# Half-visit gates: a fourth weight slot, Silu in one operation, the scaling split and the builds of sums moved

## The edit

Five things are changed in the gate part. A fourth raw weight slot (`w_extra`, in the space of the finished low halves of h) joins the ring from the third unit of visit 8 to three units before the end of the gates, so that loads go further ahead; stores and loads of partial sums keep their place relative to the units. ScalarE computes Silu in one operation in place of a Sigmoid on ScalarE and a product on VectorE (in the last visit on GpSimd). The two halves of a visit's scaling stand in two units in place of one. The builds stand elsewhere: the end of the last group's normalisation goes behind one more low half, the first two builds start one unit later, a build can be cut into its addition and the rest, and the builds round the switch from the first half to the second are spread over visits 7 and 8. The eighth `x_tmp` lies elsewhere, to make room for the slot.

```diff
+EXTRA = RAW
+EXTRA_FROM, EXTRA_TO = CH_GATE + NGV * GPV + 2, CH_MEM - 3
+def raw_slots():
+    ring, last, loads, table = list(range(RAW)), {}, [0] * (RAW + 1), []
+    for n in range(CH_OUT):
+        if n == EXTRA_FROM:
+            ring.insert(0, EXTRA)
+            last[EXTRA] = EXTRA_FROM - 3
+        slot = ring.pop(0)
+        if slot == EXTRA and n >= EXTRA_TO:
+            slot = ring.pop(0)
+        ring.append(slot)
+        loads[slot] += 1
+        table.append((slot, loads[slot], last.get(slot)))
+        last[slot] = n
+    return table, loads
...
             def load_late(n):
-                if n - RAW < CH_GATE:
-                    sp.wait_ge(hi_ready, n - (RAW - 1))
-                    sp.wait_ge(lo_ready, n - (RAW - 1))
-                else:
-                    sp.wait_ge(w_used, n - (RAW - 1))
+                before = RAW_SLOTS[n][2]
+                if is_gate(before):
+                    sp.wait_ge(w_used, before + 1)
+                else:
+                    sp.wait_ge(hi_ready, before + 1)
+                    sp.wait_ge(lo_ready, before + 1)
...
-                    a.activation(g_sigs[:, 2 * half:2 * half + 2, :], gate_y(visit)[:, 2 * half:2 * half + 2, :], ACT.Sigmoid
-                                 ).then_inc(g_sig_ready, 1)
+                a.activation(g_sigs[:, 2 * half:2 * half + 2, :], gate_y(visit)[:, 2 * half:2 * half + 2, :], ACT.Silu
+                             ).then_inc(g_done, 1)
...
-                a.activation(g_sig[:, q % 2, :], gy[:, q, :], ACT.Sigmoid).then_inc(g_sig_ready, 1)
+                a.activation(gy[:, q, :], gy[:, q, :], ACT.Silu).then_inc(g_done, 1)
...
-                if visit > NGV and i == 1:
-                    gate_sigmoids(visit - 1)
+                late = visit == NGV + 1
+                if visit > NGV and i in (1 + late, 2 + late):
+                    gate_silu(visit - 1, i - 1 - late)
...
-            def gate_times(visit):
-
-                y = gate_y(visit)
-                for half in range(2):
-                    both = slice(2 * half, 2 * half + 2)
-                    dve.wait_ge(g_sig_ready, 2 * (visit - NGV) + half + 1)
-                    v.tensor_tensor(g_sigs[:, both, :], g_sigs[:, both, :], y[:, both, :], ALU.mult).then_inc(g_done, 1)
...
-                if n == CH_GATE:
-                    for step in todo[1:]:
+                if n in (CH_GATE, CH_GATE + 1):
+                    for step in todo[1:4] if n == CH_GATE else todo[4:]:
                         step()
-                if visit == 0 and i in (1, 2):
-                    build(i - 1)
-                if visit == 0 and i == 3:
-                    sums_low(0)
+                if visit == 0 and i >= 2:
+                    build(i - 2)
                 if visit == 1:
                     if i == 0:
+                        sums_low(0)
                         sums_low(1)
                     elif i == 1:
                         turn_low(0)
-                        build(2)
+                        build_add(2)
                     elif i == 2:
                         turn_low(1)
+                        build_rest(2)
+                    else:
                         sums_low(2)
-                    else:
                         turn_low(2)
...
-                if visit == NGV - 1 and i in (1, 2):
-                    build(3 + i)
+                if visit == NGV - 1 and i == 1:
+                    build(4)
+                if visit == NGV - 1 and i == 2:
+                    build_add(5)
                 if visit == NGV:
-                    if i < 2:
-                        build(6 + i)
+                    if i == 0:
+                        build_rest(5)
+                        sums_low(4)
+                    elif i == 1:
+                        build(6)
+                        turn_low(4)
                     elif i == 2:
-                        sums_low(4)
+                        build_add(7)
                         sums_low(5)
+                        turn_low(5)
                     else:
-                        turn_low(4)
-                        turn_low(5)
+                        build_rest(7)
                         sums_low(6)
...
-                if visit > NGV and i == 0:
-                    gate_scales(visit - 1)
-                if visit > NGV and i == 2:
-                    gate_times(visit - 1)
+                late = visit == NGV + 1
+                if visit > NGV and i in (late, 1 + late):
+                    gate_scale(visit - 1, i - late)
```

More of the change, by code:

```diff
@@ L72 @@
 G_BUILDS = (("sums", 0), ("sums", 1), ("turn", 0), ("turn", 1), ("sums", 2), ("turn", 2), ("sums", 3), ("turn", 3),
-            ("sums", 4), ("sums", 5), ("turn", 4), ("turn", 5), ("sums", 6), ("turn", 6), ("sums", 7), ("turn", 7))
+            ("sums", 4), ("turn", 4), ("sums", 5), ("turn", 5), ("sums", 6), ("turn", 6), ("sums", 7), ("turn", 7))
 NPAIR = KT // 2
@@ L86 @@
 SPLIT = 2
+EXTRA = RAW
[14 more added lines that the diff above has]
+    return table, loads
+RAW_SLOTS, RAW_LOADS = raw_slots()
 def wait(e, sem, value):
@@ L238, in layer @@
         gy = at("gy", [P, 4, HALF], F32, gy_at)
-        g_sig = at("g_sig", [P, 2, HALF], F32, gy_at + 8192)
         g_part = at("g_part", [P, 3, HALF], F32, gy_at + 8192)
-        x_tmp_at = (gy_at, WLO, gy_at, gy_at, R1, R1 + 8192, R1 + 16384, R1 + 24576)
+        x_tmp_at = (gy_at, WLO, gy_at, gy_at, R1, R1 + 8192, R1 + 16384, R0)
         x_tmps = {where: at(f"x_tmp{i}", [P, 2, SEQ], F32, where) for i, where in enumerate(dict.fromkeys(x_tmp_at))}
@@ L249, in layer @@
         w_rlo = at("w_rlo", [P, RAW, 1024], F32R, WRAW)
+        w_extra = at("w_extra", [P, 1024], F32, R1 + 28672)
+        w_extra_lo = at("w_extra_lo", [P, 1024], F32R, R1 + 28672)
         gs_at = (RS, RS + 12288, RS + 24576, WLO)
@@ L370, in layer @@
         summed, p1_kept, drained = sem("summed"), sem("p1_kept"), sem("drained")
-        g_y, g_sig_ready, g_done = sem("g_y"), sem("g_sig_ready"), sem("g_done")
+        g_y, g_done = sem("g_y"), sem("g_done")
         g_stored = [sem(f"g_stored{q}") for q in range(4)]
@@ L500, in z_landed, with raw, raw_low, raw_landed @@
         def z_landed(c):
-            return 16 * (len(range(c % ZRING, CH_OUT, RAW)) + c // ZRING + 1)
+            return 16 * (RAW_LOADS[c % ZRING] + c // ZRING + 1)
+        def raw(n):
+            slot = RAW_SLOTS[n][0]
+            return w_raw[:, slot, :] if slot < RAW else w_extra[:]
+        def raw_low(n):
+            slot = RAW_SLOTS[n][0]
+            return w_rlo[:, slot, :] if slot < RAW else w_extra_lo[:]
+        def raw_landed(n):
+            slot, loads, _ = RAW_SLOTS[n]
+            return (w_loaded[slot], 16 * loads) if slot < RAW else (w0_loaded, 16 * (loads + 1))
         def xq_in(visit):
@@ L536, in load_late @@
             def load_late(n):
-                if n - RAW < CH_GATE:
-                    sp.wait_ge(hi_ready, n - (RAW - 1))
-                    sp.wait_ge(lo_ready, n - (RAW - 1))
-                else:
-                    sp.wait_ge(w_used, n - (RAW - 1))
+                before = RAW_SLOTS[n][2]
+                if is_gate(before):
+                    sp.wait_ge(w_used, before + 1)
+                else:
+                    sp.wait_ge(hi_ready, before + 1)
+                    sp.wait_ge(lo_ready, before + 1)
+                landed, _ = raw_landed(n)
                 if is_gate(n):
-                    sp.dma_start(w_raw[:, n % RAW, P:5 * P], io["w_gate"][gate_unit(n)[0] % NGV * NPAIR + gate_pair(n)]
-                                 ).then_inc(w_loaded[n % RAW], 16)
+                    sp.dma_start(raw(n)[:, P:5 * P], io["w_gate"][gate_unit(n)[0] % NGV * NPAIR + gate_pair(n)]
+                                 ).then_inc(landed, 16)
                 else:
-                    sp.dma_start(w_raw[:, n % RAW, :], io["w"][n - NHV * GPV]).then_inc(w_loaded[n % RAW], 16)
+                    sp.dma_start(raw(n), io["w"][n - NHV * GPV]).then_inc(landed, 16)
             def gate_half(a, visit, half):
@@ L604, in _ @@
                 load_w(n, n % RAW)
-            for n in range(CH_GATE, CH_MEM + RAW):
+            beside = CH_GATE - 2
+            for n in range(CH_GATE, CH_OUT):
                 if n == CH_GATE + RAW:
@@ L609, in _ @@
                 load_late(n)
[L610 to L624, removed]
+                while beside < min(RAW_SLOTS[n][2] + 1, CH_MEM + 1):
+                    beside += 1
+                    visit, i = gate_unit(beside)
+                    if i < 2 and 1 <= visit <= NGV:
+                        for q in ((0, 1), (2, 3))[i] if visit <= 2 else ((3, 0), (1, 2))[i]:
+                            store_partial(visit - 1, q)
+                    if i in (1, 2) and NGV <= visit < NHV:
+                        load_partial(visit, i - 1)
+                    if i == 3 and NGV + 1 <= visit < NHV:
+                        store_gates(visit - 1, 0)
+                    if i == 0 and NGV + 2 <= visit:
```

(97 more changed lines are left out.)

## The computation

```python
h = rms_norm(x, g_in)
proj = h @ w_in
(a_q, a_k, a_v, a_gate, b_cq, b_ckv, b_kr, b_gate, m_q, m_gate) = jnp.split(proj, points, axis=-1)
...
out_a = swa_sink_attention(qa, ka, va, a_sinks) * jax.nn.silu(a_gate)
out_b = mla_attention(qb_nope, qb_rope, kb_nope, kb_rope, vb) * jax.nn.silu(b_gate)
out_m = memory_cross_attention(qm, km, vm) * jax.nn.silu(m_gate)
return x + jnp.concatenate([out_a, out_b, out_m], axis=-1) @ w_o
```

## Baseline

| | before |
|---|---|
| median of 3 runs | 1461.76 us (1460.76 to 1461.92) |
| the profiled execution's own time | 1458.73 us |
| its span in the profile | 1456.7 us |
| mean granted TensorE clock | 0.996 |
| TensorE (PE) matmuls busy | 1408.2 us (97%) |
| VectorE (DVE) busy | 921.4 us (63%) |
| ScalarE (ACT) busy | 548.2 us (38%) |
| GpSimd (POOL) busy | 390.4 us (27%) |

### One profiled run, no edit

One profiled execution on the slowest core, in us unless ns is written; L12 is line 12 of the kernel. 1 busy time (PEld: TensorE's weight loads), 2 busy tenths in 40 slices (PEclk: granted clock), 3 DMA queues, 4 the chain that ended last, 5 costly groups with the idle time before them and its releaser, 6 DMA issues.

```text
span 1456.7 us, 18426 instructions
## 1 busy us (share of the span) xinstructions
PE 1408.2 (97%) x6942; PEld 1155.1 (79%) x6942; DVE 921.4 (63%) x1257; ACT 548.2 (38%) x951; POOL 390.4 (27%) x425
## 2 busy tenths in 40 slices
PE   9999999999999999999989999889999999999998
PEld 8888888888887788777767887766889788877887
DVE  3433241261525764598898868898688867796666
ACT  4560220303103332233334545897558522232221
POOL 1001000200201243326663123110002255564443
PEclk9999999999999999999999999999999999999999
DMA  9531231112122333335566623342003155554444
GB/s 344 218 122 58 101 106 53 43 55 97 50 101 72 110 110 100 116 110 172 185 229 220 205 76 105 101 140 95 1 20 105 59 169 171 173 166 149 159 155 166
DMA packets 78442, 181.55 MB, mean 125 GB/s; under 512 B 8192, under 2 KB 12288, under 8 KB 77088
## 3 DMA queue, kind: packets, MB, share of 16 engines
q1 hardware_dynamic: 69952, 144.21, 30.2%
q0 software_dynamic: 8272, 36.34, 6.9%
q10 hardware_dynamic: 144, 0.02, 0.0%
HBM read 134.92 MB, written 45.62 MB: 124 GB/s over the span
## 4 chain that ended last, share of the span: by engine, by line
PE 73%; DVE 14%; ACT 7%; issue 3%; DMA 2%; POOL 2%; ACTq 0%; DVEq 0%; POOLq 0%
PE ps L2130 21%; PE ps L2132 21%; PE ps L2131 21%; ACT a_p L1168 3%; PE ps L2412 2%; PE ps L2373 2%; DVE w_rlo L1326 2%; PE ps L2393 1%; DMA z<-in_w_out 1%; DVE g_part L1554 1%; DVE z_lo L2002 1%; PE ps L2379 1%; DVE x_tmp L1521 1%; PE ps L2418 1%; DMA w_raw<-in_w_gate 1%
## 5 line engine op out<-in xcount | busy, mean ns | idle before, releaser
L869 ACT ACTIVATE w_hi<-w_raw 128x896 fp32r<-128x896 f32 (+2 forms) x105 | 100.4, 957 | 482.3 <-PE ps L2132 359.0
L2130 PE MATMUL ps<-w_hi,h_hi 128*128 128x512 f32 x640 | 249.5, 390 | 0.0
L2132 PE MATMUL ps<-w_hi,h_lo 128*128 128x512 f32 x640 | 249.2, 389 | 0.0
L2131 PE MATMUL ps<-w_lo,h_hi 128*128 128x512 f32 x640 | 249.2, 389 | 0.0
L1336 DVE TENSOR_TENSOR w_lo<-w_raw,w_hi 128x1024 fp32r<-128x1024 f32 x39 | 47.8, 1226 | 240.8 <-ACT w_hi L869 240.7
L1250 ACT ACTIVATE z_hi<-z 128x896 fp32r<-128x896 f32 x64 | 61.0, 953 | 219.4 <-POOL z L850 175.1
L2130 PEld LDWEIGHTS ps<-w_hi,h_hi 128*128 128x128 f32 x640 | 120.4, 188 | 25.3 <-issue 0.4
L2132 PEld LDWEIGHTS ps<-w_hi,h_lo 128*128 128x128 f32 x640 | 120.3, 188 | 25.1
L2131 PEld LDWEIGHTS ps<-w_lo,h_hi 128*128 128x128 f32 x640 | 120.4, 188 | 24.9
L2130 PE MATMUL ps<-h_hi,w_hi 128*128 128x512 f32 x304 | 121.3, 399 | 15.6 <-DVE w_rlo L1326 15.5
L2131 PE MATMUL ps<-h_lo,w_hi 128*128 128x512 f32 x304 | 119.1, 392 | 0.0
(11 more groups left out here) (343 smaller groups left out, 3076.0 us busy)
## 6 DMA issues: line engine op xcount, KB each, us to landing
w_raw<-in_w SPq DMA_DIRECT2D x57, 512.0 KB, 3.5
w_raw<-in_w_gate SPq DMA_DIRECT2D x64, 256.0 KB, 2.7
z<-in_w_out SPq DMA_DIRECT2D x64, 256.0 KB, 2.7
x_nat<-in_x POOLq DMA_DIRECT2D x8, 1024.0 KB, 8.8
xq<-in_xT SPq DMA_DIRECT2D x32, 256.0 KB, 3.3
y_s<-xq SPq DMA_DIRECT2D x32, 256.0 KB, 2.3
xq<-y_s SPq DMA_DIRECT2D x32, 256.0 KB, 3.5
out_y<-xq SPq DMA_DIRECT2D x32, 256.0 KB, 2.1
```

What stands on the lines that cost most here:

```text
L869: a.activation(w_hi[:, n % SPLIT, wide], w_raw[:, n % RAW, wide], ACT.Copy).then_inc(hi_ready, 1)
L2130: mm(out, a_hi, b_hi, start=start, stop=False)
L2131: mm(out, a_hi, b_lo, start=False, stop=False)
L2132: return mm(out, a_lo, b_hi, start=False, stop=stop)
```

## On the chip

Run time went down by 1.0%.

| | before | after |
|---|---|---|
| median, 6 runs each | 1461.26 us (1458.14 to 1462.37) | 1444.78 us (1442.96 to 1449.40) |
| the profiled execution's own time | 1458.73 us | 1444.56 us |
| its span | 1456.7 us | 1442.6 us |
| TensorE matmuls busy | 1408.2 us | 1401.9 us |
| VectorE busy | 921.4 us | 895.2 us |

The time falls by 16.5 us. The ratio is 0.9897, with a 95% interval of 0.9878 to 0.9916.

What follows compares the result with a forecast made beforehand. The prediction took the order of work on VectorE, which delays low halves TensorE waits for, as the bound. Terms of 5, 2, 3, 3 and 2 us sum to 15, less 1, giving 1447.5 us, range 1442 to 1455.

Steps and rivals of the forecast that it cites:

- late low halves: Whole span: TensorE waits 18.4 us for low halves, 15.5 us for gate weights and 2.9 us for the first memory weight.
- The split of the scaling: VectorE's queue: second scaling no longer ahead of the low half, about 1.1 us in each of seven visits, 5 us allowed.
- Silu, forecast at 3 us: Between 777 and 800 us: no products on VectorE, and memory rows wait for a gate finished earlier; 3 us.
- The clock, forecast at 2 us: TensorE's clock falls after long waits, 0.92 between 756 and 777 us; fewer long waits give back about 2 us.
- The first builds one unit later: Start of the gates: hides the 8.15 us store that the second pair's build waits for at 468 us; 2 us.
- the term of 3 us for the slot and the spread builds: Near 605 to 650 us: first load of product visits after the switch goes a unit earlier, builds are spread; 3 us.
- packed builds as a way to lose: Plain visit: builds outlast its matmuls, low halves and last pair's sums come late, clock falls, Silu costs more; near 1466 us.
- at 1 us with the memory remainders: 1 us taken off: eighth visit holds more build work on VectorE, and memory remainders still stand before a low half.

## Review

### Why the prediction was right

The main cause of the gain is VectorE's queue. In the second half of the gate part the low half of a weight stood behind two scalings, and other low halves, and the rows of the memory, behind the products with the sigmoid. With only the scaling split and the product moved into ScalarE's Silu, and nothing else of the change, the kernel took 1446.17 us against 1458.32 us: 12.2 of the whole change's 16.5 us. The fourth slot and the new builds without them gave 5.4 us. That it was the order on VectorE, and not the weights, shows in the kernel with Silu and split alone: 40 high halves of weights waited for GpSimd there, against 31 before, and a low half took as long (1241 and 1237 ns), yet TensorE's waits between 664 and 770 us fell from 8.7 to 2.0 us.

- That TensorE is bound by late low halves, 18.4 us of waits: borne out. The waits for low halves of gate weights went from 15.5 to 2.6 us, and the one for memory weights from 2.9 to 2.6 us.
- The split of the scaling, forecast at 5 us: right in kind and about in size. With the scalings put together again the kernel took 1448.64 us, 3.9 us more (0.9926 of the kernel before beside it, against 0.9897 with the whole change), and the part from the first key-rope matmul to the first memory matmul, the gate stretch, was 6.2 us longer in the profile. Of that, 1.4 us are the lower clock behind the wait at 752 us.
- Silu, forecast at 3 us: with the Sigmoid and the product put back the kernel took 1447.17 us, 2.4 us more (0.9918 of the kernel before beside it), and the gate stretch was 6.3 us longer. Of that, 2.4 us are the start of the memory stage, as forecast, since ScalarE's last gate now releases the memory rows without VectorE, and 1.8 us a low half behind the products at 671 us. About 1.6 us fell at the switch from the first half of the features to the second, before any sigmoid ran, so that part is scatter of these profiles.
- The clock, forecast at 2 us: slow matmuls cost 1.6 us at each of two places of the gate stretch before, and 1.4 us at one after: 1.8 us. A third place before (1.4 us) lay in the memory stage, whose length did not change (51.02 and 50.99 us), so it gave nothing back.
- The first builds one unit later, forecast at 2 us: the stalls near 468 and 482 us, 3.5 us, are gone, and one of 1.1 us at 511 us is new.
- The step that failed is the term of 3 us for the slot and the spread builds near 605 to 650 us. That stretch went from 5.2 us lost (1.6 + 2.0 + 1.6 of lower clock) to 6.1 us (1.2 + 3.5 + 1.4). The late weight of the kernel before, whose differences GpSimd ended at 642.6 us, is gone. That the slot removed it is not shown: with three slots and the old builds they ended at 640.3 us, and the switch (630 to 664 us) lost 2.2 us at full clock, much as with four slots and the old builds (2.4 us). The packed builds hold VectorE to 646.6 us and delay the drain of visit 8, the plain visit, and TensorE waits 2.9 us for a PSUM bank instead. With only the builds put back in their old places that wait was gone, but the first stalls returned, and the time was the same within its interval (1445.92 us). The prediction had named packed builds as a way to lose, at 1 us with the memory remainders, and looked for late low halves rather than a late drain.

That the sum held so closely is partly luck, because the misses cancel. The visits 9 to 15 up to the first memory matmul gave 13.8 us (15.5 to 1.7 us, the lower clock included), more than the terms for split, Silu and clock (10 us) together, and the stretch from 600 to 664 us lost 0.9 us more instead of giving 3.

The gate stretch gained 17.1 us, but the span of the profiled execution 14.1 us: its start was 1.0 us later, and the work from the first up-projection to the end took 609.0 us against 606.9 us. The loss is behind the first matmul with the output weights: from there to the end it took 321.7 us before and 324.2 after, and 319.7 to 324.2 us in all these profiles, with the same code, so I read nothing into it. The gate stretches come from one profile each. The undone parts differ from the whole change by 0.7 to 3.9 us in time, of the size of the scatter of these runs, so what each part is worth by itself is less sure than that Silu and the split are the larger share. The 12.2 and 5.4 us were measured beside the same runs of the kernel before, and add up to 17.6 us against 16.5, within that scatter.

### What to carry to other kernels

Where an engine has time on average but another waits for one of its results, look at what stands in the queue between two such results, and move or split that; here 1.1 us less between two low halves removed waits in visit after visit. An earlier load helps only if the load is what ends the wait: with three slots 34 high halves waited for GpSimd, and the kernel took 1445.50 us against 1444.78 with four, because VectorE was the later one. And when work is packed into another stretch, count everything that stretch's queue must deliver, drains that free banks as well as operands.

### What the runs showed of the hardware

- A Silu of 128x1024 took 1.06 us on ScalarE, as the Sigmoid did, and each kernel loaded a function table once for it (1.28 us). The Trainium skill, "ScalarE: Activation LUTs", section "What ACT_TABLE_LOAD costs", has one rate for every function and 1283 ns for a load; the trace agrees.
- In the changed kernel the low half of a 128x896 weight mostly took 1.08 us, and up to 1.62 us. The five that took longer than 1.09 us all ran beside a GpSimd subtraction, but so did many at 1.08 us. GpSimd's operations on 128x128 took 0.46 to 2.39 us. The Trainium skill, "SBUF — State Buffer", section "Who interferes with whom", has VectorE operations with two SBUF inputs contend with GpSimd instructions that read SBUF. The spreads are in line with that; no run here isolated it.
- The granted clock fell to the 1.2 GHz level behind some waits and not behind others of like length. In the kernel before, matmul starts 2.22 us apart at 643 us were followed by eight distances of 0.42 to 0.43 us, and starts 2.60 us apart at 480 us by none. With old builds, 2.89 us apart at 479 us were followed by eight distances of 0.42 to 0.43 us; with slot and builds alone, 2.93 us apart at 753 us were not.
